# Reading and transposing the first latent tiles ahead of the modulation weights

### What does this kernel compute?

```python
m = silu(cond) @ w_mod + b_mod                 # (6 * 1024,): sh1, sc1, ga1, sh2, sc2, ga2
hc = rmsnorm(ctx, g_pre_mix) * (1.0 + sc1_c) + sh1_c
hx = rmsnorm(x, g_pre_mix) * (1.0 + sc1_x) + sh1_x
z = h @ w_in                                   # 1024 -> 5120: u_pool, u_lru, u_gate, g_pool, g_lru
xc = centred_dwconv1d(u_lru)
h_f, h_b = RG-LRU scans of xc, forward and backward, from the context's last states
y_pool = pool_mixer(u_pool)                    # windows 2, 4, 8, 16 over a 32 x 64 grid
y_lru = (h_f + h_b) * gelu(u_gate)
m = sigmoid(g_pool) * (y_pool @ w_proj_pool) + sigmoid(g_lru) * (y_lru @ w_proj_lru)
x = x + ga1_x * rmsnorm(m @ w_out, g_post_mix)
fx = conv_ffn(rmsnorm(x, g_pre_ffn) * (1.0 + sc2_x) + sh2_x)    # 1024 -> 2 x 3072 -> 1024, 3x3 conv
x = x + ga2_x * rmsnorm(fx, g_post_ffn)
```

### Which lines change?

SyncE's queue issues the four tiles of group 0 ahead of the sixteen modulation blocks. ScalarE squares them before its first row eviction. TensorE transposes chunks 0 to 3 of group 0 between row pieces 3 and 4, chunks 4 to 7 after the last columns. GpSimd waits for row piece 12 before it loads the first projection weight, and issues the second and the third one normalization later.

```diff
--- before.py
+++ after.py
@@ -480,11 +480,11 @@
                     i = e.matmul(out, wt[:, k * 128:(k + 1) * 128], src[:, k, :], start=k == 0, stop=k == 7)
                 i.then_inc(pe_done, 1)
 
-            def turn(g):
+            def turn(g, cs=N8):
 
                 t0, nt = XG[g]
                 e.wait_ge(*(s_xnc.last if g == 4 else s_xn[t0 + nt - 1]))
-                for c in N8:
+                for c in cs:
                     by = s_hv[g, c] if g < 4 and c in HV[g] else s_h[g, c]
                     out = open_bank(("h", g, c), by, c % 4)
                     for i in range(nt):
@@ -561,16 +561,17 @@
             e.wait_ge(*s_silu[0])
             cols = hold(s_der["bc"], 6)
             for q in R4:
+                if q == 1:
+                    e.wait_ge(*d_ident[0])
+                    turn(0, R4)
                 out = hold(s_row[q], 4 + q % 2)
                 for i in range(4 * q, 4 * q + 4):
                     e.wait_ge(*d_wm[i // 2].last)
                     row_piece(i, wmb[i], out)
-                if q == 1:
-                    e.wait_ge(*d_ident[0])
                 if q:
                     columns(q - 1, modrow[:, 512 * q - 512:512 * q], cols[:, 8 * q - 8:8 * q])
             columns(3, modrow[:, 1536:2048], cols[:, 24:32])
-            turn(0)
+            turn(0, range(4, 8))
             turn(1)
             e.wait_ge(*s_hv[0, HV[0][-1]])
             e.wait_ge(*s_h[0, HA[0][-1]])
@@ -955,11 +956,10 @@
                     for ol in R2:
                         quarter_out(g, p, ol)
 
-            for q in range(3):
-                row_in(q)
             for t in range(4):
                 square(t)
-            row_in(3)
+            for q in R4:
+                row_in(q)
             for g in range(3):
                 for t in range(4 * g + 4, 4 * g + 8):
                     square(t)
@@ -1621,12 +1621,13 @@
                 e.tensor_tensor(out=rsA[:, c], in0=msA[:, c], in1=mhalf[:, 0:nt], op=ALU.pow).then_inc(*s_rsA.tick((g, 1)))
 
             norm(0)
+            e.wait_ge(pe_done, full["piece", 12])
             load_win(0)
             norm(1)
+            norm(2)
             load_win(1)
-            norm(2)
+            norm(3)
             load_win(2)
-            norm(3)
             e.wait_ge(pe_done, full["h", 3, 7])
             load_win(3)
             zero_u(0)
@@ -1784,11 +1785,10 @@
                     src = tok(ctok, i) if g == 4 else tok(xtok, t0 + i)
                     e.dma_start(out=xa[t0 + i], in_=src).then_inc(*d_xa[(t0 + i) // 2].tick(t0 + i))
 
-            for i in N8:
+            load_xa(0)
+            for i in N16:
                 load_wm(i)
-            for i in range(8, 16):
-                load_wm(i)
-            for g in range(5):
+            for g in range(1, 5):
                 load_xa(g)
             e.dma_start(out=sx, in_=crow.partition_broadcast(128)).then_inc(*d_crow.tick(0))
```

### Where does the old version spend its time?

How to read it: one execution, slowest core, us unless ns; L and a number is a source line. 1 busy time by engine, 2 the same in 40 slices (tenths; PEclk the granted TensorE clock), 3 DMA queues, 4 the chain that set the end, 5 groups by cost and what they waited for, 6 DMA issues and landing times.

```text
span 1299.3 us, 17665 instructions; the slowest of 8 cores (1283.0 to 1299.3 us)
## 1 busy us (share of the span) xinstructions
PE 1187.1 (91%) x5634; PEld 550.0 (42%) x5634; DVE 959.0 (74%) x790; ACT 685.5 (53%) x889; POOL 227.6 (18%) x386
## 2 busy tenths in 40 slices
PE   6889999887999988799998887999989999999997
PEld 1543444343444433344544443455534444444443
DVE  0589897466988888734546988998889999999222
ACT  1662334876999999114555766555554444443111
POOL 0121100010011111101113342211112233221000
PEclk9899999998999999899999997999989999999999
DMA  8947342735566474993435567886476777775231
GB/s 279 312 120 178 90 106 74 186 82 138 142 158 150 119 146 114 192 221 122 139 127 111 134 146 137 128 158 113 68 126 110 117 119 125 122 125 115 63 112 69
DMA packets 71144, 175.18 MB, mean 135 GB/s; under 512 B 14080, under 2 KB 15504, under 8 KB 69008
## 3 DMA queue, kind: packets, MB, share of 16 engines
q0 software_dynamic: 35168, 77.09, 38.0%
q1 hardware_dynamic: 28976, 95.40, 21.7%
q10 hardware_dynamic: 6912, 1.58, 0.6%
HBM read 166.42 MB, written 34.35 MB: 155 GB/s over the span
## 4 chain that ended last, share of the span: by engine, by line
PE 68%; DMA 8%; issue 7%; DVE 7%; ACT 7%; SPq 2%; POOL 1%; ACTq 0%; DVEq 0%; POOLq 0%
PE psum L816 12%; PE psum L782 11%; PE psum L797 11%; PE psum L480 11%; PE psum L623 4%; PE psum L654 3%; DMA arena<-t1S 3%; PE psum L764 3%; PE psum L634 2%; PE psum L754 2%; PE psum L808 2%; DMA arena<-xtok 1%; DMA arena<-arena 1%; ACT arena L1138 1%; PE psum L643 1%
## 5 line engine op out<-in xcount | busy, mean ns | idle before, releaser
L1482 DVE SCALAR_TENSOR_TENSOR arena<-arena 128x1024 f32<-128x1024 f32 x322 | 394.5, 1279 | 22.1 <-DMA arena<-arena 9.6
L480 PE MATMUL psum<-arena 128*128 128x512 bf16 x1024 | 237.0, 384 | 3.0 <-ACT arena L1052 3.0
L797 PE MATMUL psum<-arena 128*128 128x512 bf16 x768 | 175.9, 383 | 14.6 <-DVE arena L1495 14.5
L782 PE MATMUL psum<-arena 128*128 128x512 bf16 x768 | 178.1, 386 | 7.0 <-ACT arena L1161 3.6
L816 PE MATMUL psum<-arena 128*128 128x512 bf16 x768 | 168.4, 379 | 0.8 <-DVE arena L1505 0.8
L480 PEld LDWEIGHTS psum<-arena 128*128 128x128 bf16 x1024 | 100.7, 99 | 123.8 <-issue 13.0
L782 PEld LDWEIGHTS psum<-arena 128*128 128x128 bf16 x768 | 75.9, 100 | 100.0 <-issue 16.2
L797 PEld LDWEIGHTS psum<-arena 128*128 128x128 bf16 x768 | 74.0, 98 | 103.3 <-issue 19.7
L816 PEld LDWEIGHTS psum<-arena 128*128 128x128 bf16 x768 | 75.1, 98 | 91.6 <-issue 1.2
L1158 ACT ACTIVATE arena<-psum 128x1024 f32<-128x1024 f32 x48 | 49.1, 1023 | 87.7 <-PE psum L782 53.8
L1029 ACT ACTIVATE arena<-psum,arena 128x1024 f32<-128x1024 f32 (+1 forms) x96 | 79.2, 910 | 18.2 <-DVE arena L1367 10.6
(11 more groups left out here) (138 smaller groups left out, 1706.8 us busy)
## 6 DMA issues: line engine op xcount, KB each, us to landing
arena<-wup POOLq DMA_DIRECT2D x96, 256.0 KB, 6.8
arena<-xtok SPq DMA_DIRECT2D x32, 512.0 KB, 17.7
arena<-arena POOLq DMA_DIRECT2D x30, 512.0 KB, 5.5
arena<-wmod SPq DMA_DIRECT2D x24, 512.0 KB, 13.5
arena<-win POOLq DMA_DIRECT2D x40, 256.0 KB, 6.0
gelS<-arena SPq DMA_DIRECT2D x8, 1024.0 KB, 8.1
arena<-wmodt SPq DMA_DIRECT2D x16, 512.0 KB, 8.6
arena<-gelS SPq DMA_DIRECT2D x8, 1024.0 KB, 6.7
```

The source lines that it names most:

```text
L480: i = e.matmul(out, wt[:, k * 128:(k + 1) * 128], src[:, k, :], start=k == 0, stop=k == 7)
L782: m = e.matmul(rows(out, 128), wgb[u % 3][:, k * 128:(k + 1) * 128], hf4[:, t0 + 4 * p:t0 + 4 * p + 4, k, :], start=k == 0, stop=k == 7)
L797: m = e.matmul(rows(out, 128), wub[u % 3][:, k * 128:(k + 1) * 128], hf4[:, t0 + 4 * p:t0 + 4 * p + 4, k, :], start=k == 0, stop=k == 7)
L1482: e.scalar_tensor_tensor(out=rows(sums_of(u), 64), in0=gp3s[u % 3][:, dy:dy + 16, dx:dx + 64], scalar=V("ffn_conv_w", t * 24 + j), in1=row ...
```

### How long did it take before?

| | |
|---|---|
| median of 3 runs | 1299.49 us (1298.84 to 1348.51) |
| profiled execution | 1300.88 us; span of its slowest core 1299.3 us |
| TensorE busy | 1187.1 us (91%) |
| VectorE busy | 959.0 us (74%) |
| ScalarE busy | 685.5 us (53%) |
| chain that ended last | PE 68%, DMA 8%, issue 7%, DVE 7%, ACT 7% |

### What was expected?

The first 75 us were taken as bound by one chain: first weight pair, row pieces, columns, VectorE. 6.4 + 2.0 - 3.3 = 5.1 us later, 4.7 at the end: 1299.5 + 4.7 = 1304.2 us, range 1297 to 1310.

### Did it help?

Change in run time: +0.52%.

| | before | after |
|---|---|---|
| median | 1298.84 us (1297.51 to 1348.51, 5 runs) | 1305.59 us (1303.13 to 1401.47, 5 runs) |
| ratio, 95% interval | | 1.0052 [1.0037, 1.0067] |
| profiled execution, its slowest core's span | 1300.88, 1299.3 us | 1305.59, 1304.0 us |
| mean span of the eight cores in it | 1292.5 us | 1299.1 us |
| TensorE, VectorE, ScalarE busy | 1187.1, 959.0, 685.5 us | 1185.2, 958.9, 685.9 us |

The kernel became about half a per cent slower; the busy times changed by 1.9 us (TensorE, downward) and less, so the loss is waiting.

What follows compares the result with a forecast made beforehand.

Steps and rivals of the forecast that it cites:

- The first weight pair comes 6.4 us later (two pairs at 3.21 us each): Start of TensorE's row pieces: two latent pairs ahead of the weights delay it and 33.7 us of modulation by 6.4 us.
- The early transposes lie in the modulation and add 2.0 us: TensorE's modulation: sixteen early transposes stand inside it and, by 3.91 us for 32, add 2.0 us.
- 3.3 us are saved, because the evictions follow the modulation by 0.7 us in place of 4.0 us: VectorE behind the modulation: early normalization and four full banks let evictions follow by 0.7 us, not 4.0, saving 3.3 us.
- Group 1's squares cost at most half a microsecond at that point: ScalarE behind the last row piece: VectorE evicts for 4.22 us meanwhile, so these squares add at most half a microsecond.
- The shift then stays at 4.5 to 5 us, 4.7 us at the end: Later groups, paced by VectorE, keep 4.5 to 5 us; nearly gapless TensorE from 72 us carries 4.7 us to the end.
- Projection weights loaded later cost nothing: Projection weight loads behind the modulation: though later, they still come before their use.
- TensorE at the lower clock through the modulation: Rival: TensorE idle until 17 us stays slow, doubling some 28 us of matmuls, about 1328 us; over 2% slower has 0.02.
- Weights that share the transfer engines with the tiles and are hardly delayed: Rival at the first loads: pieces start with almost no delay, no loss, about 1299 us; no separate chance given.

### Why the time rose as predicted, and where one step of the sum failed

The main cause: four latent tiles, 2 MB, were put ahead of the modulation weights in one queue, and TensorE's first work, the first row piece of the modulation (the sixteen row pieces and the columns made from them), waits for the first two weight blocks. On the mean of the eight cores it starts at 18.50 us in place of 12.58 us. With the load order alone changed it started at 18.68 us, with eight tiles ahead at 24.71 us, and with the four tiles behind eight weight blocks at 12.40 us, although the early squares, normalization and transposes were kept. The prediction gave 1304 us (1297 to 1310 us); the measured median is 1305.59 us against 1298.84 us, a ratio of 1.0052 [1.0037, 1.0067]. That the number is so near is in part luck: two terms that were counted 0.5 and 0.4 us too high hid some of a saving that was counted 2.4 us too high.

Point by point (means of the eight cores of one execution, where nothing else is said):

- *The first weight pair comes 6.4 us later (two pairs at 3.21 us each).* Measured 5.9 us, and 6.2 us for the next four tiles. The spacing of pairs, read where ScalarE's squares waited for them, thus gave the delay within half a microsecond. The trace moves 335 GB/s on the slowest core from 20 to 45 us, before and after. The Trainium skill, in "HBM Reference", section "Specifications (TRN2)", gives about 358 GB/s as the share of a core when both cores of a pair read, and the measured rate lies 6% below that. In "DMA: Bandwidth & Descriptors", section "Two DMAs through the same engine are not ordered", it says that within one queue of one DMA engine descriptors start in order, though an earlier one need not have finished writing when a later one completes; weights that come later by about the time of all the tiles ahead of them agree with the order of the starts.
- *The early transposes lie in the modulation and add 2.0 us.* Measured 1.97 us in the trace. With all of them put back behind the columns the modulation fell from 35.73 to 33.75 us. Against the kernel before it grew by 1.6 us only (34.13 to 35.73 us), as it takes 33.6 to 33.8 us with the tiles ahead and no early transposes.
- *3.3 us are saved, because the evictions follow the modulation by 0.7 us in place of 4.0 us.* This is the step that failed: the saving was sized on the slowest core, and credited to the wrong part of the change. The cores' first evictions stood 0.94 to 4.08 us behind the modulation before, 2.79 us as a mean, and 3.97 us on the core that was read. After the change it is 0.84 us on all eight. So the mean core gains 1.95 us, of which 1.6 us are left at the transposes of group 1 and 1.3 us at those of group 3. On the slowest cores alone it would be 3.1 us and, at group 3, 2.9 us. Nor does it come from the early squares and transposes: with only the load order changed, group 0 was normalized at 51.88 us in place of 20.32 us on the slowest core, and the evictions still began 0.92 us behind the modulation (mean). What took the wait away is that the tiles have landed when ScalarE turns to them: before the change its squares of group 0 waited 0 to 3.73 us for tiles, and the eviction came the later the longer they had waited, from 0.94 us behind the modulation with no wait to 4.08 us with 3.73 us of it; with the load order changed they waited on no core. That order brings the tiles earlier and the modulation 5.6 us later (its end at 52.30 us in place of 46.70 us); what each of the two gives was not measured apart.
- *Group 1's squares cost at most half a microsecond at that point.* VectorE waited 0.71 us for them on the slowest core. They did not come to stand behind the last row eviction by the change, as the prediction had it: they stood there before, too (43.99 us, behind the eviction at 43.00 us). ScalarE squares group 1 only behind that eviction, and the chain of four squares, reciprocal root and normalization puts group 1's transposes 8.23 us behind the end of the modulation. That mean distance was 8.22 or 8.23 us in all six profiled executions of five kernels that had the tiles at quite different times, with early transposes and without them, and two cores of the kernel before were at 8.23 and 8.24 us already. With the four squares ahead of the last row eviction it was 7.44 us.
- *The shift then stays at 4.5 to 5 us, 4.7 us at the end.* Measured 6.2 us at the transposes of group 3 and 6.6 us in the mean span. From 4.7 to 6.2 us: the start came 0.5 us less late than predicted and the modulation grew by 0.4 us less than by the 2.0 us, but 1.3 us were saved where 3.7 us (6.4 + 2.0 - 4.7) had been counted.
- *Projection weights loaded later cost nothing.* In the trace after, TensorE has no wait for one of them between 55 and 300 us. It was not tried alone.
- *TensorE at the lower clock through the modulation.* It did not happen: from the second row of pieces on, sixteen of these matmuls take 7.03 us after as before, and the granted clock from 20 to 45 us was 1.00 on all eight cores of both (the 2.4 GHz level). The first sixteen took 8.66 us, 1.6 us more; before, the first thirty-two took 1.9 us more than twice 7.03 us. The clock fell only behind the modulation, before as after: from 44 to 100 us its mean was 0.91 in both. *Weights that share the transfer engines with the tiles and are hardly delayed.* It did not happen either, as the first point shows.

Taken apart at the transposes of group 3, the load order costs 3.8 us (72.63 to 76.40 us with it alone) and the moved work 2.4 us (76.40 to 78.82 us), of which the early transposes are nearly all: without them the start was 76.37 us, with the early squares, the early normalization and GpSimd's new order kept. So these three neither cost nor bring anything that shows at this point. Two executions with the load order alone gave 76.40 and 76.05 us, so each part is known to some 0.4 us. How the 2.4 us appear in the time at the end was not measured apart, since the run without the early transposes fell on a chip on which the kernel before, too, took 1329.96 us at the least.

### What carries over to other kernels?

Put ahead in a queue only what is needed before the work that now starts first; everything else delays that work by its own transfer time, here about 3 us for each megabyte (5.9 and 6.2 us for 2 MB). Part of that can be hidden behind loads that the engine consumes more slowly than they arrive: TensorE took 3.5 us for a pair of weight blocks (7.03 us for two), and pairs landed 3.2 us apart. With the tiles behind eight blocks the transposes of group 3 started at 74.89 us in place of 78.82 us; the ratios, 1.0029 [1.0010, 1.0048] and 1.0052 [1.0037, 1.0067], point the same way but their intervals overlap. Before a piece of work is moved ahead to fill a wait, look for the next chain behind that wait: here the transposes of group 1 came 8.2 us behind the modulation in every kernel with the tiles moved, whatever was done to group 0, so group 0's head start bought nothing and its transposes, moved from idle time of TensorE into its busiest stretch, cost their full 2 us. When the cores start at times scattered by several microseconds, size a wait by its mean over the cores, not by the slowest core, stage by stage; a distance that stays equal to 0.01 us across kernels points to a chain that was not touched.

### What did the runs show of the hardware?

The landing of the first weight pair differs between the cores of one execution by 4.1 us before (10.64 to 14.70 us) and by 2.7 us after (17.14 to 19.81 us), although all cores issue the same loads. Yet there is no such spread in what hangs on the engines alone: the 8.23 us from the end of the modulation to the transposes of group 1 were within 0.02 us on all eight cores in five of the six executions with the tiles moved (in the sixth one core had 8.31 us). The delay by four tiles is 5.9 to 6.2 us, whether they are the first four or another four behind these.

The 32 transposes of group 0 took 6.26 us on the slowest core of before, with a granted clock of 0.50 from 46 to 52 us (the 1.2 GHz level), and 4.48 us on core 5 of the same execution, with 1.00 from 48 to 52 us. After the change the way from the end of the modulation to the transposes of group 3 was 25.1 to 25.2 us on the three cores whose granted clock from 60 to 80 us was 0.75 to 0.83, and 24.1 to 24.3 us on the five with 0.90 or 0.91. That the clock is the cause of this microsecond was not tried.
